# A hybrid decoder layer on eight cores: the scaled x behind the half sums, and q, k, v of the mLSTM scan loaded one chunk ahead

**Profiler page.** The page is one execution under the profiler, slowest core; times in us unless marked ns, Lnnn a source line. Parts: engine busy times, 40 slices in busy tenths (PEclk is TensorE's granted clock), DMA queues, the critical chain, the costliest instruction groups (busy, mean ns, idle before and its releaser), DMA issues.

```text
span 3153.3 us, 44891 instructions; the slowest of 8 cores (3119.1 to 3153.3 us)
## 1 busy us (share of the span) xinstructions
PE 2714.4 (86%) x16788; PEld 1577.3 (50%) x16943; DVE 1489.4 (47%) x1870; ACT 961.4 (30%) x1932; POOL 155.4 (5%) x298
## 2 busy tenths in 40 slices
PE   5987797899777889968867778999999999999994
PEld 5444465455344556535434454445555555456662
DVE  5552255555334665544425453356666666611114
ACT  2341232354224555523333332222222222200000
POOL 0000000000000000000000000000000000000000
PEclk9998997899898999989988999999999999999997
DMA  7331254337995333458987676844344434244443
GB/s 183 52 69 27 63 116 76 73 66 142 242 227 127 83 84 83 87 132 206 215 221 176 166 181 154 190 105 73 71 71 72 73 71 71 39 107 92 99 86 133
DMA packets 132835, 362.92 MB, mean 115 GB/s; under 512 B 33648, under 2 KB 50680, under 8 KB 129674
## 3 DMA queue, kind: packets, MB, share of 16 engines
q0 software_dynamic: 42048, 152.37, 29.3%
q1 hardware_dynamic: 79918, 188.76, 20.8%
q10 hardware_dynamic: 10656, 18.91, 2.4%
HBM read 417.88 MB, written 94.46 MB: 162 GB/s over the span
## 4 chain that ended last, share of the span: by engine, by line
PE 70%; DMA 15%; DVE 7%; issue 3%; ACT 2%; SPq 2%; DVEq 0%; ACTq 0%
PE ps L487 35%; PE ps L498 13%; PE ps L979 11%; DMA s_ssd<-arena 5%; DMA s_C<-arena 4%; DVE arena L1359 4%; PE ps L710 3%; DVE arena L1362 2%; PE ps L880 2%; DMA arena<-vsp 2%; DMA arena<-xpre 1%; SPq L1987 1%; PE ps L477 1%; DMA hms<-arena 1%; SPq L1985 1%
## 5 line engine op out<-in xcount | busy, mean ns | idle before, releaser
L487 PE MATMUL ps<-arena 128*128 128x512 bf16 (+3 forms) x6681 | 1113.8, 325 | 28.7 <-DVE arena L1576 9.6
L487 PEld LDWEIGHTS ps<-arena 128*128 128x128 bf16 x6816 | 570.3, 98 | 571.9 <-issue 31.1
L498 PE MATMUL ps<-arena 128*114 128x512 bf16 (+2 forms) x2775 | 667.5, 393 | 18.0 <-ACT arena L1044 8.2
L1362 DVE SCALAR_TENSOR_TENSOR arena<-arena,pps 128x1184 f32<-128x1184 f32 (+5 forms) x309 | 436.7, 1417 | 311.5 <-ACT arena L1339 82.4
L498 PEld LDWEIGHTS ps<-arena 128*114 128x114 bf16 (+2 forms) x2784 | 367.2, 135 | 256.1 <-issue 52.8
L1359 DVE TENSOR_TENSOR arena<-arena 114x456 bf16<-114x456 f32 (+12 forms) x367 | 354.3, 988 | 272.6 <-ACT arena L1171 110.0
L979 PE MATMUL ps<-arena 128*128 128x384 bf16 x2112 | 346.3, 328 | 8.3 <-DVE arena L1359 8.3
L1359 DVE TENSOR_TENSOR arena<-arena,ps 128x384 f32<-128x384 f32 (+4 forms) x185 | 158.2, 869 | 405.7 <-PE ps L979 263.4
L1895 POOL DMA_DIRECT2D arena<-wu x290 | 153.9, 532 | 2929.5 <-PE ps L487 1174.3
L1359 DVE TENSOR_TENSOR arena<-ps,arena 128x1026 f32<-128x1026 f32 (+3 forms) x224 | 174.4, 811 | 253.3 <-PE ps L487 65.7
L979 PEld LDWEIGHTS ps<-arena 128*128 128x128 bf16 x2112 | 207.5, 98 | 147.0 <-issue 11.7
(11 more groups left out here) (233 smaller groups left out, 1873.6 us busy)
## 6 DMA issues: line engine op xcount, KB each, us to landing
arena<-wu POOLq DMA_DIRECT2D x290, 512.0 KB, 6.2
arena<-st_ssd SPq DMA_DIRECT2D x32, 512.0 KB, 8.7
s_ssd<-arena SPq DMA_DIRECT2D x32, 512.0 KB, 12.3
arena<-st_C SPq DMA_DIRECT2D x32, 512.0 KB, 8.7
s_C<-arena SPq DMA_DIRECT2D x32, 512.0 KB, 10.6
arena<-xres SPq DMA_DIRECT2D x16, 577.0 KB, 9.4
h1s<-arena SPq DMA_DIRECT2D x16, 577.0 KB, 8.6
arena<-h1s SPq DMA_DIRECT2D x16, 577.0 KB, 6.7
```

The source lines that it names most:

```text
L487: m = e.matmul(bank(b0 + si)[:, 0:n], lhsT=w[:, kc * 128:kc * 128 + 128], rhs=src[:, kc, o:o + n], start=kc == 0, stop=kc == KC - 1)
L498: m = e.matmul(out[0:L, :], lhsT=src[:, kc, off:off + L], rhs=w[:, (kc % 4) * 512:(kc % 4) * 512 + 512], start=kc == 0, stop=kc == KC - 1)
L1362: return e.scalar_tensor_tensor(out=out, in0=a, scalar=s, in1=b, op0=op0, op1=op1).then_inc(s_dve, dve(*ev))
```

**Timings so far.**

| | before |
|---|---|
| runs, us | median 3148.7 (3144.66 to 3151.4) |
| profiled execution, its own time, us | 3154.89 |
| its span, us (core 0, the slowest; the others 3119.1 to 3142.6) | 3153.3 |
| busy share of the span: PE, DVE, ACT, POOL | 86%, 47%, 30%, 5% |
| mean granted TensorE clock, core 0 | 0.939 |
| DMA moved, mean rate | 362.92 MB, 115 GB/s |

**Task.**

```python
def ssd_scan(x, dt, A, Bm, Cm, S0, L):            # chunks of L tokens
    def step(S, inp):
        cum = jnp.cumsum(dtc * Ag, axis=1)
        decay = jnp.exp(jnp.where(causal[None, :, :, None], seg, -jnp.inf))   # seg = cum_t - cum_s
        CB = jnp.einsum('btgn,bsgn->btsg', Cc, Bc)
        y = jnp.einsum('btsg,btsge,bsge,bsgep->btgep', CB, decay, dtc, xc)
        y = y + jnp.einsum('btgn,bgepn,btge->btgep', Cc, S, jnp.exp(cum))
        tail = jnp.exp(cum[:, -1:] - cum) * dtc
        S = S * jnp.exp(cum[:, -1])[..., None, None] + jnp.einsum('bsgn,bsge,bsgep->bgepn', Bc, tail, xc)
        return S, y

def mlstm_scan(q, k, v, ig, lf, C0, n0, m0, L):
    def step(carry, inp):
        W = jnp.exp(Dm - m_t[:, :, None]) * jnp.einsum('bthd,bshd->btsh', qc, kc)
        num = jnp.einsum('btsh,bshv->bthv', W, vc) + wi[..., None] * jnp.einsum('bthd,bhdv->bthv', qc, Cp)
        h = num / jnp.maximum(jnp.abs(den), jnp.exp(-m_t))[..., None]
        C_new = dec[..., None, None] * Cp + jnp.einsum('bsh,bshd,bshv->bhdv', sc, kc, vc)
        n_new = dec[..., None] * npv + jnp.einsum('bsh,bshd->bhd', sc, kc)

def hybrid_layer(h, seg_lens, states, params):
    u = rmsnorm(h, norm1_w) @ w_in
    z, xBC, dt_raw, q, k, v, i_raw, f_raw, o_raw = jnp.split(u, IN_SPLITS, axis=-1)
    ...                                            # causal conv and silu of xBC, gates, both scans
    y_ssd = (y_ssd + ssd_D.astype(f32)[:, None] * xs.astype(f32)).astype(h.dtype)
    y_ssd = rmsnorm(y_ssd.reshape(Bsz, T, SSD_D_INNER) * jax.nn.silu(z), ssd_norm_w)
    h_ml = rmsnorm(h_ml, ml_norm_w.reshape(ML_HEADS, ML_V_DIM)).reshape(Bsz, T, ML_D_INNER)
    y_ml = jax.nn.sigmoid(o_raw) * h_ml
    h = h + jnp.concatenate([y_ssd, y_ml], axis=-1) @ w_out
    up = rmsnorm(h, norm2_w) @ w_up
    up, ffn_new = causal_dwconv(up, ffn_buf, ffn_conv_w, ffn_conv_b)
    gate, val = jnp.split(up, 2, axis=-1)
    h = h + (jax.nn.silu(gate) * val) @ w_down
```

**Change tried.** Four things are done.

- In QKV the scaled x of a chunk moves from the `b` step of quarter 4 to the `py` step of quarter 5, which stands behind the half sum; the two halves of the state's decay move from the `b` steps of quarters 5 and 7 to those of 2 and 5.
- In O_STEPS four rests come ahead of `kt` 9.
- In P1 the load of q, k, v for chunk c + 2 is issued behind `cu` c 3 and waits for TensorE alone; the gate's load is a step of its own (`ogl`), behind the same wait for `yml` as before. The start of P1 is reordered for TensorE (`kt` 0 ahead of `sy`, five rests between) and for SP's queue.
- The scratch buffers `ob` and `jk`, the state buffers `CSb` and the residual buffers `h1b` change addresses, and the waits at the head of P1 are cut to those that the new overlaps need.

The diff, with parts of its context left out:

```diff
--- before.py
+++ after.py
@@ -164,7 +164,7 @@
 QKV_STEPS = merge([("qk", n, h) for n in range(QK_SEGS) for h in range(2)] + halves("v", 40), QKV_SIDE)
 
 O_STEPS = merge(halves("o", 40),
-                [("ml", 9), ("cl", 0), ("cl", 1), ("kt", 9), ("kq", 9, 0), ("kq", 9, 1), ("sn0",), ("mp", 0, 0), ("mp", 0, 1)] +
+                [("ml", 9), ("cl", 0), ("cl", 1)] + [("rest",)] * 4 + [("kt", 9), ("kq", 9, 0), ("kq", 9, 1), ("sn0",), ("mp", 0, 0), ("mp", 0, 1)] +
                 [s for q in range(16) for s in ([("ms", q, 0), ("ms", q, 1)] + ([("mp", q + 1, 0)] if q < 15 else []) + [("ms", q, 2), ("ms", q, 3)] +
                                                 ([("mp", q + 1, 1)] if q < 15 else []))])
 
@@ -173,15 +173,20 @@
 
     def nxt(*st):
         return [st] if c < 8 else []
-    st = nxt("ml", c + 1) + [("nu", c, 0), ("cu", c, 0), ("cu", c, 1)] + nxt("kt", c + 1) + [("ho", c, 0)] + nxt("cs", c + 1, 0)
-    st += [("nu", c, 1)] + nxt("kq", c + 1, 0) + [("cu", c, 2), ("cu", c, 3)] + nxt("kq", c + 1, 1) + [("ho", c, 1)] + nxt("cs", c + 1, 1)
-    return st + [("yn", c, 0), ("yn", c, 1)]
-
-
-P1_SIDE = [("sfin",), ("cs", 0, 0), ("cs", 0, 1), ("sy", 0), ("sy", 1), ("kt", 0), ("kq", 0, 0), ("kq", 0, 1)]
+    st = [("nu", c, 0), ("cu", c, 0), ("cu", c, 1)] + nxt("kt", c + 1) + [("ho", c, 0)] + nxt("cs", c + 1, 0)
+    st += [("nu", c, 1)] + nxt("kq", c + 1, 0) + [("cu", c, 2), ("cu", c, 3)]
+    if c < 7:
+        st.append(("ml", c + 2))
+    st += nxt("kq", c + 1, 1) + [("ho", c, 1)]
+    if c < 7:
+        st.append(("ogl", c + 2))
+    return st + nxt("cs", c + 1, 1) + [("yn", c, 0), ("yn", c, 1)]
+
+
+P1_SIDE = [("sfin",), ("ogl", 1), ("cs", 0, 0), ("cs", 0, 1), ("kt", 0)] + [("rest",)] * 5 + [("sy", 0), ("sy", 1), ("kq", 0, 0), ("kq", 0, 1)]
 for c_ in range(9):
     P1_SIDE += ml_steps(c_)
-P1_STEPS = [("og", 9), ("ml", 0)] + merge([("p1", n, h) for n in range(48) for h in range(2)], P1_SIDE)
+P1_STEPS = [("og", 9)] + merge([("p1", n, h) for n in range(48) for h in range(2)], P1_SIDE)
 
 
 def build_nc(at):
@@ -367,14 +372,16 @@
         ml_base = o_[0]
         mnw = f4(2048)
         ob = [f4(512) for _ in range(5)]
+        ob = ob[4:] + ob[:4]
...
-        CSb = [f4(2048), f4(2048), CSb2]
+        CSb1 = f4(2048)
+        CSb = [f4(2048), CSb1, CSb2]
...
         og = [f4(2048) for _ in range(2)]
+        jk = [f4(256) for _ in range(4)]
         h1b = [f4(1154) for _ in range(3)]
-        jk = [f4(256) for _ in range(4)]
...
@@ -890,18 +897,16 @@
                         e.wait_ge(s_act, at["ygM", c, 0])
                     elif c == 8:
                         e.wait_ge(s_act, at["ygM", 7, 1])
-                    elif c != 9:
-                        e.wait_ge(s_dve, at["ksal", c + 1])
+                    else:
+                        e.wait_ge(s_dve, at["ksal", 0 if c == 9 else c + 1])
...
                 elif st[0] == "kt":
                     c = st[1]
                     e.wait_ge(s_qk[c % 2], at["qk_in", c])
-                    if c == 1:
-                        e.wait_ge(s_dve, at["ksal", 0])
-                    else:
-                        e.wait_ge(s_act, at["ygM", c - 2 if c else 9, 1])
+                    if c:
+                        e.wait_ge(s_act, at["ygM", c - 2 if c > 1 else 9, 1])
                     kt(c)
                 elif st[0] == "kq":
                     c, hf = st[1:]
@@ -1281,15 +1286,13 @@
...
-            for i in range(5):
-                e.wait_ge(s_ob[i], at["og_st", 35 + i])
-            for i in range(3):
-                for hf in range(2):
-                    e.wait_ge(s_CSo[i][hf], at["CS_out", (15, 13, 14)[i], hf])
+            for hf in range(2):
+                e.wait_ge(s_CSo[1][hf], at["CS_out", 13, hf])
+            e.wait_ge(s_ob[0], at["og_st", 35])
             for st in P1_STEPS:
                 if st[0] == "sfin":
-                    e.wait_ge(s_pe, at["nums", 15, 1])
                     for hf in range(2):
+                        e.wait_ge(s_pe, at["nums", 15, hf])
                         sq_heads(9, hf, 2 + 2 * hf)
                         rt_heads(9, hf)
                 elif st[0] == "cs":
@@ -1654,14 +1657,15 @@
                     if hq in (3, 6):
                         own()
                         d_term(c, hq // 6)
-                    elif hq == 4 and c != 9:
-                        e.wait_ge(s_pe, at["yt", PREVC[c], 1])
-                        xtail_of(c)
-                    elif hq in (5, 7) and c != 9:
-                        hf = hq // 7
+                    elif hq in (2, 5) and c != 9:
+                        hf = hq // 5
                         v = Sst[:, hf * 1024:hf * 1024 + 1024]
                         e.wait_ge(s_act, at["Sb", c, hf])
                         tt(h64(v), h64(v), dec[:, c, 16 * hf:16 * hf + 16].unsqueeze(2).to_broadcast([128, 16, 64]), ALU.mult, "S_dec", c, hf)
+                elif st[0] == "py" and st[2] == 5 and st[1] != 9:
+                    c = st[1]
+                    e.wait_ge(s_pe, at["yt", PREVC[c], 1])
+                    xtail_of(c)
                 elif st[0] == "py" and st[2] % 4 == 3:
                     c, hq = st[1:]
...
@@ -1790,6 +1794,7 @@
                     for hf in range(2):
                         e.wait_ge(s_pe, at["nums", 15, hf])
                         head_den(9, hf)
+                        e.wait_ge(s_CSo[2][hf], at["CS_out", 14, hf])
                     head_out(9, 0, 2)
                     head_out(9, 1, 4)
                 elif st[0] == "kt":
@@ -2011,10 +2016,9 @@
 
             for i in range(5):
                 e.wait_ge(s_ob[i], at["og_st", 35 + i])
-            for i in range(3):
+            for i in (1, 2):
                 for hf in range(2):
                     e.wait_ge(s_CSo[i][hf], at["CS_out", (15, 13, 14)[i], hf])
-            e.dma_start(out=s_n, in_=nnew[:].rearrange("p s h -> p (s h)")).then_inc(s_out, n_out())
 
             def xr_load(j):
                 if j >= 3:
@@ -2022,18 +2026,25 @@
                 e.dma_start(out=h1b[j % 3], in_=xres[j]).then_inc(s_xr[j % 3], n_xr[j % 3]("xr_in", j))
             for st in P1_STEPS:
                 if st[0] == "og":
-                    for j in range(3):
-                        xr_load(j)
                     og_load(9)
+                    xr_load(0)
+                    e.wait_ge(s_pe, at["cus", 15, 3])
+                    ml_load(0)
+                    for hf in range(2):
+                        e.wait_ge(s_CSo[0][hf], at["CS_out", 15, hf])
+                    xr_load(1)
+                    og_load(0)
+                    ml_load(1)
+                    xr_load(2)
+                    e.dma_start(out=s_n, in_=nnew[:].rearrange("p s h -> p (s h)")).then_inc(s_out, n_out())
                 elif st[0] == "ml":
                     c = st[1]
-                    if c == 1:
-                        e.wait_ge(s_dve, at["yml", 9, 1])
-                        e.wait_ge(s_pe, at["cus", 15, 3])
-                    elif c:
-                        e.wait_ge(s_dve, at["yml", c - 2, 1])
-                        e.wait_ge(s_pe, at["cu", c - 2, 3])
+                    e.wait_ge(s_pe, at["nu", c - 2, 1])
+                    e.wait_ge(s_pe, at["cu", c - 2, 3])
                     ml_load(c)
+                elif st[0] == "ogl":
+                    c = st[1]
+                    e.wait_ge(s_dve, at["yml", c - 2 if c > 1 else 9, 1])
                     og_load(c)
                 elif st[0] == "p1" and st[2] and st[1] % 3 == 2:
                     j = st[1] // 3
```

**Predicted.** TensorE was taken to set the pace in QKV and the P1 chunks, with holes, and transfers to fill only the O stretch. Terms -19 + 0 - 3 - 35 = -57 us gave 3092 against the median 3148.7, range 3066 to 3126.

**Outcome.** Run time went down by 1.6%.

The changed kernel takes 0.9843 of the time of the kernel before, with a 95% interval of 0.9816 to 0.9869: 49 us less, some 3100 us (3099.16 to 3104.12) against 3148.7. All medians and ratios here are of undisturbed executions, and each run is set against the kernel before on its own chip.

A forecast was written before the change was run, and what follows sets the result against it.

The forecast's parts named there:

- Scan, -19: QKV: scaled x behind the half sum shortens nine `py` waits; -19.7 + 7 - 6.5 = -19 us, ends -13 and -26.
- The give-back at the transposes of x: QKV: eviction of the next chunk's x now stands behind `xtail`; 0.9 us for each of eight successors, +7.
- The clock: QKV: lowered clock behind the 3.74 us waits costs TensorE 1.3 us in five chunks; removing it gives -6.5.
- O, 0: O stretch: two more o tiles ahead of the sample transposes gain 0, since transfers end the stretch; ends -3 and +4.
- Start, -3: Head of P1: stall keeps its end, but ten p1 halves instead of seven are done by `nu`; -3 us, ends 0 and -8.
- Loads, -35: P1 chunk part: loads issued some 6 us earlier per chunk remove most k transpose waits; -35 us, ends -19 and -46.
- I take 1.1 each, 8, and 3 for the clock: 11 of 45.9: P1 chunk part: of 45.9 us in waits and clock loss, 11 stay after the earlier loads.
- 23 to 27: P1 chunk part: us of load waits and clock loss left if transfers stretch by 1.19; worked out, not taken.
- Loads still late: P1: early loads queued behind h1 stores and residual tiles gain nothing; P1's part -19, sum -41 or -38, about 3110; chance 0.13.
- Full bandwidth: P1: transfers do not stretch and the residue of 11 vanishes; sum -68, 3081 us; no chance of its own.
- Scan unchanged: QKV: the wait only moves to x's eviction and the clock, so no gain; sum -38, 3111 us; chance 0.09.
- Slower by residual tiles: P1: SP's two stops per chunk delay residual loads, holding VectorE and p1's banks; +14, 3163 us; chance 0.06.

The follow-up runs named there:

- without later loads: Changed kernel with q, k, v of chunks 2 to 8 not loaded in P1, that computation left out; ratio 0.9849, chunk part 198.8 us.
- VectorE's stops at `cu` spread away: Changed kernel with steps put between consecutive `cu`, which also moves the k transposes one step forward; ratio 0.9851, chunk part 207.2 us.
- the same order without loads: Changed kernel with `cu` steps spread and q, k, v of chunks 2 to 8 not loaded; ratio 0.9781, chunk part 182.5 us.
- all three edits: Changed kernel with second decay half behind the second half sum, `cu` steps spread, and k loaded a chunk earlier on its own semaphore; ratio 0.9756, 3078 us.
- the repeat: The changed kernel itself run once more, unaltered, as base for other runs; ratio 0.9862, 3108 us.

**Why the prediction was right, and where it was off.**

**Sum.** Forecast -57, measured -49 by the ratio; 3092 against 3100, inside the range.

**Scan, -19.** Measured -20.8, or -23.4 against the run with it undone. The net is right, its terms are not. The waits at `py` were to fall by 19.7 and fell by 11.9 (mean 31.5 to 19.6): 2.1 in four early chunks as worked out, but 1.0 in the first, where the row waits for ScalarE, 1.3 in the later, where VectorE's row is cut short by its own wait for TensorE, and `py` 7 got new waits. The give-back at the transposes of x was set at 7 and is 2.9 (7.2 to 10.1). The clock was set at 6.5 from the five early chunks; what is left of the 20.8 after the waits, 11.8, is the clock's, in agreement with the busy time, 13.6 us less on core 0 and 12.8 on the mean of the cores. The prediction counted the five early chunks alone; behind three of the four later waits the clock had been 0.59 too. The mis-sized terms cancel, so that the net is right within 2 us is luck.

**O, 0.** Measured -2.7 for the stretch, and no difference between rests and none. Right, and in keeping with the reason given, that the stretch ends by its transfers: TensorE waits 4 us longer without the rests and ends no later. No run takes the transfers away to prove it.

**Start, -3.** The stall kept its length and changed its reason from the gate to k, as forecast, and three half tiles more were done. With the early loads the start is worth 7.8 (run with it undone), without them it costs 4. The prediction had no such dependence.

**Loads, -35.** Measured -25.0 for the chunk part, of which 4 belong to the start, so -21. On the mean of the cores the waits at the k transposes fell by 23.3 (30.8 to 7.5; forecast 25.9, which is 33.9 less 8). The clock gave 8.7 (busy time 180.7 to 167.9, less the 4.1 of the three half tiles; forecast 9). And VectorE's waits rose by 11.1, a term that the prediction put at nothing. This is the step that failed, and most of the 14 that are missing: the prediction counted p1 halves between `cu` and `kt`, but not between one `cu` and the next, where the new step list has 9 pairs with none instead of 3.

The step "I take 1.1 each, 8, and 3 for the clock: 11 of 45.9" came out, at 7.5 for the waits and 2.4 for the clock (busy time 167.9 against 165.5 without later loads), but by luck. With most of VectorE's stops at `cu` spread away, the loads were waited for 19.5 us and the busy time was 7.5 us above that of the same order without loads (170.9 against 163.4): 27, the upper end of the 23 to 27 that the prediction had worked out and not taken, some of it by the earlier transposes of that edit. The ground for 23 to 27 did not hold either: transfers did not stretch by 1.19. The loads of chunks 2 to 8 landed 11.1 us after their issue on the mean of the cores, before and after, at 169 and 190 GB/s on core 0. What is waited for comes from their unequal places in SP's queue and in TensorE's list.

**Rivals.** Loads still late: its sign, waits near 20 us, did not show (7.5), so it does not explain the smaller gain; its mechanism holds for the loads issued right behind a residual load. The prediction's evidence for it was no contrast, since the load of chunk 4, at 1752.51 in the earlier trace rows, stood as close behind a residual load as that of chunk 5. Before, core 0:

```profile
1751.96 0.39 SPq L2022 DMA_DIRECT2D arena<-xres  x1
```

The Trainium skill, "DMA: Bandwidth & Descriptors", in its section on queues, rings and completion order, says that each DMA engine takes the descriptors of one ring in order, though a later one may finish first. The trace agrees on the order: in both kernels all 40 loads of chunks 2 to 8 that were issued less than 1.5 us behind a residual load landed behind it, by 3.5 to 6.6 us. Full bandwidth: its premise held, since transfers did not stretch, and its conclusion did not, for a residue of waits stayed. Want of bandwidth was not the reason: with all three edits the chunk part moves 213 GB/s at a share of 0.89 with next to no wait for a load. Scan unchanged: refuted. Slower by residual tiles: refuted for this change. Their median landing in the chunk part is 9.2 us after, where the rival needed 17.5, and VectorE waited for none of them on any core:

```profile
arena<-xres SPq DMA_DIRECT2D x13, 577.0 KB, 9.2
```

With all three edits it is 11.6 us, and there the rival begins to show. On core 0 VectorE's adds waited 12.2 us for residual tiles, and right behind the longer of the two waits stands the 2.9 us wait of TensorE at `cu` shown above (second row: total us, times, longest):

```profile
arena<-xres SPq DMA_DIRECT2D x13, 577.0 KB, 11.6
...
DVE arena L1364 <- DMA arena<-xres: 12.2, 2, 8.9
```

**Not tried.** A third buffer for v, more distance between SP's residual loads and the loads of q and v, or a spread of the state updates that leaves the k transposes in place. What keeps `nu` waiting 10 to 12 us for VectorE in every version after the change (6.0 before, means of the cores) stays open.

**What to carry to other kernels.**

When a wait is taken away, ask which loop closes next: here the round of a load and the chain of state adds lay 8 us apart, so shortening one alone gave 8 us or nothing, and both 22 to 25. Free each buffer by its own last reader, not with the group it was loaded in: k alone, a chunk earlier on its own semaphore, gave as much as no load at all. And after any edit of a step list count again what lies between neighbouring steps of a chain, since inserted steps shift the filler work everywhere behind them.

**What the runs showed of the hardware.**

The granted clock was the larger half of the scan's gain. On core 0 it was 0.59 to 0.73 behind eight waits of 2.48 to 3.81 us before, and 1.00 behind all nine after. Over the eight cores it was below 1.00 behind 60 of the 72 waits at `py` 4 before and behind 2 of 72 after, both of them the one wait of 2.81 us that each core still has; in the repeat it was 6 of 72, all at that same wait. Behind the 64 waits of 1.18 to 1.62 us it was 1.00 each time. The length of the wait alone does not decide it in these rows: 1.00 also followed one wait of 2.48 us before, and the wait of 2.81 us was followed by 1.00 on core 0 and by 0.67 on core 6. Before, core 0:

```profile
1223.30:1227.50 4.20, 4.09 (x34) 2.79 (x36) 3.40 (x4) 1.69 (x5) 0.00 (x0) 1.00 0.00 0
```

After, core 0 and core 6:

```profile
1011.40:1014.90 3.50, 3.43 (x32) 2.46 (x33) 2.68 (x3) 1.52 (x5) 0.53 (x1) 1.00 0.05 17
...
1018.00:1021.50 3.50, 3.46 (x26) 2.60 (x27) 2.71 (x3) 0.99 (x4) 0.53 (x1) 0.67 0.00 0
```

How long a load took to land went with what SP had issued ahead of it. In the changed kernel the 0.9 MB of q, k and v landed 12.3 to 14.7 us after their issue when that was less than 1 us behind a residual load of 577 KB, and after 6.9 to 11.6 us when it was 4 us or more behind one.
